# A decoder block on one core: the attention read-back ahead of SyncE's loads, one drain on GpSimd, and the first turned token tile ahead of both halves of the scaling

**Profile.** How to read it: one execution, slowest core, us unless ns; L and a number is a source line. 1 busy time by engine, 2 the same in 40 slices (tenths; PEclk the granted TensorE clock), 3 DMA queues, 4 the chain that set the end, 5 groups by cost and what they waited for, 6 DMA issues and landing times. The chain is left out here.

```text
span 1757.3 us, 27646 instructions
## 1 busy us (share of the span) xinstructions
PE 1737.4 (99%) x9949; PEld 1384.6 (79%) x9949; DVE 940.3 (54%) x1894; ACT 235.1 (13%) x618; POOL 696.5 (40%) x779
## 2 busy tenths in 40 slices
PE   9999999999999999999999999999999999999997
PEld 8889658889578897588885777887777778888776
DVE  5566676478674776764774883433423233323332
ACT  2021110211100211102111101110111101101011
POOL 5943622045121234120450124445445455555552
PEclk9999999999999999999999999999999999999999
DMA  7673852544734437425444489998888999988984
GB/s 293 227 243 110 337 184 92 175 150 161 258 104 150 149 111 280 154 87 177 148 164 150 159 320 336 349 341 327 344 346 333 337 350 343 347 340 329 347 330 177
DMA packets 139195, 424.37 MB, mean 241 GB/s; under 512 B 55334, under 2 KB 69982, under 8 KB 106528
## 3 DMA queue, kind: packets, MB, share of 16 engines
q1 hardware_dynamic: 59648, 321.58, 49.7%
q0 software_dynamic: 28160, 63.17, 10.1%
q10 hardware_dynamic: 51248, 37.82, 6.6%
HBM read 377.71 MB, written 70.85 MB: 255 GB/s over the span
## 5 line engine op out<-in xcount | busy, mean ns | idle before, releaser
L1202 PE MATMUL ps_proj<-hnT,wo 128*128 128x128 f32 (+4 forms) x992 | 199.5, 283 | 0.0
L1202 PE MATMUL ps_scores_rows<-hnT,wo 128*128 128x128 f32 (+4 forms) x992 | 197.7, 281 | 0.0
L1204 PE MATMUL ps_proj<-hnT,wo 128*128 128x128 f32 (+4 forms) x992 | 197.7, 281 | 0.0
L1204 PE MATMUL ps_scores_rows<-hnT,wo 128*128 128x128 f32 (+4 forms) x992 | 197.7, 281 | 0.0
L1202 PEld LDWEIGHTS ps_proj<-hnT,wo 128*128 128x128 f32 x992 | 153.8, 191 | 13.6 <-issue 13.6
L1859 POOL DMA_INDIRECT xin<-hn_rows,idx_quad x116 | 117.3, 1011 | 117.8 <-DVE hnT L2881 43.3
L1202 PEld LDWEIGHTS ps_scores_rows<-hnT,wo 128*128 128x128 f32 x992 | 153.1, 191 | 0.0
L1204 PEld LDWEIGHTS ps_proj<-hnT,wo 128*128 128x128 f32 x992 | 153.0, 191 | 0.0
L1204 PEld LDWEIGHTS ps_scores_rows<-hnT,wo 128*128 128x128 f32 x992 | 153.0, 191 | 0.0
L790 PE MATMUL ps_proj<-hnT,ww 128*128 128x256 f32 x640 | 151.9, 379 | 0.0
L790 PEld LDWEIGHTS ps_proj<-hnT,ww 128*128 128x128 f32 x640 | 119.8, 190 | 16.6 <-issue 1.4
(11 more groups left out here) (538 smaller groups left out, 3351.5 us busy)
## 6 DMA issues: line engine op xcount, KB each, us to landing
wo<-in_w_gu SPq DMA_DIRECT2D x128, 1024.0 KB, 7.8
ww<-in_w_slots SPq DMA_DIRECT2D x40, 1024.0 KB, 5.0
og<-in_w_dn SPq DMA_DIRECT2D x32, 1024.0 KB
vx<-in_w_dn SPq DMA_DIRECT2D x32, 1024.0 KB
xin<-in_x SPq DMA_DIRECT2D x16, 512.0 KB, 7.7
ww<-w_v_sums SPq DMA_DIRECT2D x16, 512.0 KB, 4.5
xres<-in_x SPq DMA_DIRECT2D x16, 512.0 KB, 6.3
x_rows<-x ACTq DMA_DIRECT2D x16, 512.0 KB, 3.2
```

The source lines that it names most:

```text
L1202: pe.matmul(GU[m][:, 0:n_], wo[:, kt, m * P:(m + 1) * P], xT[:, kt, 0:n_], start=(kt == 0), stop=(kt == KT - 1), skip_group_check=True)
L1204: mm = pe.matmul(GU[m][:, CAP:CAP + n_], wo[:, kt, FF + m * P:FF + (m + 1) * P], xT[:, kt, 0:n_], start=False, stop=(kt == KT - 1), skip_g ...
```

**Old kernel.**

- median of 3 runs: 1753.34 us (1752.7 to 1755.32)
- the profiled execution's own time: 1759.02 us
- its span: 1757.3 us
- TensorE matmul busy: 1737.4 us, 99% of the span
- VectorE, ScalarE, GpSimd busy: 54%, 13%, 40%
- granted TensorE clock, mean: 0.995
- block 0, 183 to 262 us: `attention_rows<-yn`, issue to landing: 10.2 us
- the same stretch: `hn2T<-attention_rows` (the read-back), median of 4: 8.5 us
- the read-back over all four blocks, issue to landing, median: 2.1 us
- SyncE's issues in block 0: `vx<-w_out_sums` and `ww<-in_w_slots` (1 MB each): from 185.89 and from 186.43 us
- SyncE's issues of the four `xin<-in_x` (0.5 MB each) in block 0: from 198.34 us
- GpSimd's last step of the next block's row norms (`ssx`, L1620) in block 0: starts at 218.88 us, takes 1.04 us

**Task.**

```python
def hybrid_layer(x, ...):                         # x: 1 x 2048 x 1024, float32
    hn = rms_norm(x, norm_mix)
    proj = hn @ w_in + b_in
    q, k, v, o, ig, fg, cb, cc, cx = jnp.split(proj, SPLIT_POINTS, axis=-1)
    h_m = mlstm_chunkwise(qf, kf, vf, log_i, log_f).reshape(b_sz, s_len, D_MLSTM)
    y_m = sigmoid(o) * h_m
    y_c = short_gated_conv(cb, cc, cx, conv_w)
    x = x + jnp.concatenate([y_m, y_c], axis=-1) @ w_out
    hn2 = rms_norm(x, norm_ffn)
    moe = hier_moe(hn2.reshape(b_sz * s_len, d), ...)   # 4 groups of 8 experts, top 2
    return x + moe.reshape(b_sz, s_len, d)
# and at the very end rms_norm(x, norm_final)
```

**Modification.** SyncE, before it issues the load of the weight sum `wt_d[2]`, waits for the read-back of the block's last tile; the four loads of the next block's rows come ahead of that weight sum and of `load_w(0)` instead of behind them. GpSimd drains once before it reads the count of overflow items, near the end. VectorE turns the first token tile of new rows before the scaling of the first half of the next block's turned `x`, where it stood between the two halves.

```diff
@@ SyncE, in each block
                 sp.wait_ge(S_("update_done"), (b + 1) * CT)
                 own_instruction(sp)
+                sp.wait_ge(S_("y_quad_loaded"), TQ * 16 * (b + 1) * CT)
+                own_instruction(sp)
+                with sp.If(b < NB - 1):
+                    for t in range(CT):
+
+                        sp.wait_ge(S_("part_done"), part_end(b, NS - 1, 4))
+                        own_instruction(sp)
+                        load_x(b + 1, t)
                 sp.dma_start(vflat[:, 0:KH * 512], wt_d[2]).then_inc(S_("w_out_sum_loaded4"), 16)
                 with sp.If(b < NB - 1):
                     slot_free(sp, b, SLOTS_B - 2)
                     load_w(0)
-                    for t in range(CT):
-
-                        sp.wait_ge(S_("part_done"), part_end(b, NS - 1, 4))
-                        own_instruction(sp)
-                        load_x(b + 1, t)
                     for half in range(2):
@@ GpSimd, after the last expert's gathers
+            pool.drain()
             n = pool.value_load(n_over[0:1, 0:1], min_val=0, max_val=OVMAX)
@@ VectorE, in each block's output projection
                 out_reads(1, ("p1",))
                 if b < NB - 1:
+                    turned_tile(b, 0)
                     norm_scaled(b + 1, 0)
-                if b < NB - 1:
-                    turned_tile(b, 0)
                     norm_scaled(b + 1, 1)
```

**Estimate beforehand.** TensorE was taken to bound the kernel, at 99% of the span. From 1753.3 us, minus 6.1 us for the pause and slow matmuls, plus 0.5 us, came about 1747.7 us, 8 in 10 between 1745.2 and 1752.2.

**Outcome.** Change in run time: +0.34%.

The changed kernel took 1760.54 us (median of 7 runs, 1758.54 to 1763.97), the kernel before in the same session 1753.45 us (7 runs, 1752.7 to 1755.32). The ratio is 1.0034, with a 95% interval of 1.0020 to 1.0048: slower by a third of a per cent, 7.1 us by the medians. The profiled execution of the changed kernel took 1762.19 us, with a span of 1760.6 us.

The account below looks back on a forecast made before the run.

Parts of the forecast that it names:

- The first pause: Block 0, sixth product of the output projection: TensorE's 2.95 us wait behind VectorE, with slow matmuls after it, would go.
- the 6.1 us of the sum: Block 0's output projection: gain from removing the 2.95 us pause and 3.15 us of slow matmuls.
- The read-back of the attention rows landed in time: Last attention tile, block 0: the read-back had to land only 3 us earlier to remove the pause; more was expected.
- the 219.9 us forecast: GpSimd's row norms would stay near 219.9 us, so VectorE gets only about 4 us earlier to the new rows.
- the held loads have slack: SyncE's held loads in block 0: weight sum wanted about 218 us, scaled x not before 228 us.
- the wrong term of the sum, 0.5 us: Router's product in block 0: it should wait no more than half a microsecond, added as 0.5 us.
- The counter-case: Held loads, 7 MB from about 203 us, crowd the new rows' stores and re-reads; second pause returns 6 us: 1753 us.
- Only block 0 gains: Block 1 shows no pause, so the gain was expected in block 0 only.
- VectorE's order: At the new rows: the 2.08 us turn no longer stands behind 2.7 us of scaling, which helps the router's product.

**Why the prediction was wrong.**

The prediction was 1747.7 us (1745.2 to 1752.2), faster; the changed kernel took 1760.54 us against 1753.45, ratio 1.0034.

**The main cause.** The change took one pause of TensorE away in block 0 and made a longer one about 18 us later in the same block. The held loads (SyncE's weight sum, weights and rows) left the DMA engines at 66 GB/s from 196 to 200 us, where they had moved 425 GB/s, and filled them from 220 to 238 us. In that time the new rows of tile 0 make their trip through memory and back, and the re-read stands last in SyncE's queue. The trip took 21.8 us: 6.9 us until the rows were stored and SyncE issued the re-read at 227.84 us, and 14.9 us from there to the turn. With all loads at their old place and the same order on VectorE it took 3.9 + 7.6 = 11.5 us, TensorE did not wait at the router's product, and the kernel kept its time (1754.81 us, ratio 1.0004). In the changed kernel TensorE stood 11.18 us there, and the granted clock averaged 0.65 from 238 to 256 us. Block 0's output projection, up to the first matmul of block 1, grew by 65.86 - 58.32 = 7.5 us. With 3 MB of SyncE's loads (two of weights, and the residual rows) issued behind the re-reads in block 0 only, and all else of the change in place, the trip was back at 11.5 us, the wait fell to 0.84 us and the kernel took 1755.01 us, the same as the kernel before beside it (ratio 1.0002).

**What held.** The first pause, 2.95 us and 3.15 us of slow matmuls behind it, went as forecast: the sixth product of the output projection runs in 3.60 us without a wait, and up to the router's product TensorE was 6.28 us quicker, for the 6.1 us of the sum. The read-back of the attention rows landed in time (2.7 us from issue, against 8.5), and the row norms of the next block came at 218.38 + 1.04 = 219.4 us, near the 219.9 us forecast.

**The step that failed: "the held loads have slack".** I checked when each held load is itself wanted, and that was right: no load's own consumer stood waiting in block 0. I did not ask what stands behind them. The store and the re-read of the new rows use the same engines, and the re-read the same queue. From this came the wrong term of the sum, 0.5 us, for a router's product that "should not wait more than half a microsecond": it waited 11.18 us, and from there to the first matmul of block 1, slow matmuls included, TensorE took 13.8 us longer than before. The trace of the kernel before had the answer: its DMA engines were full until 224 us (share 1.00 from 220 to 224, 0.44 from 224 to 226), so what does not move early must move later. From 194 to 208 us the changed kernel moved 2.1 MB less, and 1.9 MB of it came between 224 and 238 us, where the engines had had room (273 GB/s).

**The counter-case was the right mechanism, mis-sized.** The prediction named, as the strongest way to no gain, held loads that crowd the trip of the new rows, and let the second pause and its slow clock give 6 us back. They cost 13.8 us. Besides the full engines the re-read had SyncE's own loads ahead of it, which needed 17 to 21 us to land. With the re-reads on ScalarE's queue and all loads held, tile 0's took 8.0 us from issue to the turn and not 14.9, and TensorE's wait was 5.58 us; the loads had gone out 3.35 us earlier in that execution, so how much of this is the queue alone is not shown. The rest of the wait stayed, with the engines still full. The Trainium skill, page "DMA: Bandwidth & Descriptors", section "Issuing engines are not separate DMA queues", says that DMAs from the different issuing engines end on the same 16 DMA engines and interleave, and that starting them from several engines only saves the time to issue them. The run agrees with the first: on another queue the re-reads took 5.8 us to land on full engines, and not the 3.4 us of those on nearly empty ones. With the second it does not fit well: the time from issue to landing itself fell, from 9.2 to 5.8 us, as far as that was the queue.

**"Only block 0 gains."** Blocks 1 and 2, which had no pause before, together lost 483.97 - 481.92 = 2.05 us, mostly by small waits of the same kind: 0.72 us at the router's product of block 2, and 0.22 and 0.53 us behind VectorE, which had stood at the turn for 2.98 and 4.10 us. With the two re-reads on ScalarE's queue these blocks took 481.94 us.

**VectorE's order** was forecast to help. Alone, on the kernel before, it changed nothing (ratio 1.0004, 0.9995 to 1.0014). In the changed kernel its effect is not clear of the noise: with the old order put back the ratio was 1.0021 (1.0010 to 1.0032), against 1.0034 (1.0020 to 1.0048), and the wait at the router's product 9.35 us against 11.18. A turn that waits for a DMA until 240 us is late in either order.

**Was 6.1 us ever to be had?** Not shown. With VectorE's new order alone the same pause cost 2.94 us and 1.80 us of slow matmuls, 4.7 us in all, so 6.1 us is one execution's figure. With both pauses gone, by weights and residual rows issued behind the re-reads in every block, block 0's output projection took 53.77 us, 4.55 us less than before, but that kernel lost more in blocks 1 and 2. Where only block 0 was reordered so, a third pause of 3.03 us came up behind VectorE, whose sums ran slow beside GpSimd's late weight sums. In these runs taking one wait away brought the next one up, and gave less than the wait itself.

**What stays open.** By the profiles the changed kernel reaches the experts 10.1 us later than before (1005.72 against 995.60), while the medians at the end differ by 7.1 us. The profiled run of before was itself 5.6 us above its median, with a pause of 2.16 us among the experts that the changed one lacks, so one pair of traces cannot say how much of a loss the experts make up. The drain near the end was not run by itself; it was in the kernel with block 0 reordered, which came out at a ratio of 1.0002, so the loss does not hang on it.

**What to carry to other kernels.**

A load that is held back is not free because its own consumer has slack: find in the trace what uses the same queue and the same DMA engines after it, and when the backlog then ends. Here 2.1 MB that did not move between 194 and 208 us came back as a trip through memory of 21.8 us instead of 11.5. If one small transfer is to go first, check which other small transfers with a waiting engine it pushes the large ones onto, and follow each engine's program order one step beyond the edit: late weights stopped GpSimd for 29 us ahead of a norm that everybody waited for.

**What I had not expected of the hardware.**

A sum of VectorE over 128x1024 with two inputs in SBUF took 1.22 us beside an idle GpSimd, and 2.18 and 2.28 us while GpSimd ran its own sums of weights (242.13 to 250.62 us in the run with the new load order in block 0 alone). The four sums together took 1.18 + 2.18 + 1.69 + 2.28 = 7.33 us there, against 1.19 + 1.23 + 1.22 + 1.22 = 4.86 us in the changed kernel, where GpSimd had finished earlier; those 2.5 us are most of the third pause of 3.03 us. In the kernel with only the weights moved GpSimd ended at 246.41 us, and there the last of the four sums, from 247.41 us on, took 1.21 us again. The Trainium skill, page "GPSIMD Engine Reference", section "Specifications", says that GpSimd's SBUF interfaces are shared with VectorE, with contention for VectorE instructions with two SBUF inputs; the rows agree. So moving a load in time can slow another engine without touching its work.
